# Dilated attention with tokens in parity order, in head-pair steps, and the values projected last

## What was changed

Within the dilated layer the query tokens are taken in two tiles, even and odd ones. Since the dilations of groups two and three are even, such a query tile meets only the key tile of its own parity there, so their k and v are laid out by parity too; group one keeps its two key tiles in natural order. A step is now one pair of heads and one query tile: per head 4 blocks (512 columns), with the two heads' matmuls taken in turns (partitions 0 to 63 and 64 to 127). All q and k of a half are projected first and v last, with the scores of steps 0 to 3 and the transposes of steps 0 and 1 among the units of v; units of the next projection stand in steps 6 and 7. The values of groups two and three are projected from x read by parity (a stride of two), and the output is put back into token order when it is evicted.

```diff
+DW = 4 * P
+STEPS = 2 * PAIRS
...
     for hh in range(2):
-        for g in range(NG if kind == "dil" else 1):
-            steps += [("q", hh, g), ("k", hh, g), ("v", hh, g)]
-        steps.append(("attn", hh, 0))
+        if kind == "dil":
+            steps += [(what, hh, g) for g in range(NG) for what in "qk"] + [("v", hh, g) for g in range(NG)]
+        else:
+            steps += [("q", hh, 0), ("k", hh, 0), ("v", hh, 0), ("attn", hh, 0)]
...
-def bank_of(kind, what, hh):
-
+def bank_of(kind, what, hh, g=0):
+
+    if kind == "dil":
+        return {"q": 6 if (hh, g) == (1, 0) else 0, "k": 2, "v": (6, 0, 2)[g]}[what]
...
+        xph, xpl = (v.rearrange("p k t m -> p k (t m)").rearrange("p k (w t) -> p k t w", t=NT) for v in (xh, xl))
+
+        def dil_o():
+
+            return ps[:, 2:4, :].rearrange("p b (c k w) -> p (b c) k w", c=2, k=NT)
+
+        def by_token(of):
+
+            return of.rearrange("p c t m -> p c (t m)").rearrange("p c (w k) -> p c k w", k=NT)
...
+                    if kind == "dil" and (what, g) != ("k", 0):
+                        ins = act.activation(dst.rearrange("p c (k w) -> p c k w", k=NT)[:, :, :, t * HD:(t + 1) * HD],
+                                             ps[:, 4 + t, :].rearrange("p (c w k) -> p c k w", c=4, k=NT), ACT.Copy)
+                    else:
+                        ins = act.activation(dst[:, 0:n, t * P:(t + 1) * P],
+                                             ps[:, 4 + t, 0:n * P].rearrange("p (c m) -> p c m", m=P), ACT.Copy)
...
+            def dil(i, u0):
+
+                def exps(hh, s):
+                    act.wait_ge(s_done.sem, s_done.at(i, hh, s))
+                    for m in range(2):
+                        n = 2 * s + m
+                        ins = act.activation(dsc[:, s % 3, m], dsc[:, s % 3, m], ACT.Exp, bias=nmx[:, 0, n:n + 1], scale=-1.0,
+                                             accum_out=nmx[:, 1, n:n + 1])
+                    ins.then_inc(e_done.sem, 1)
+
+                def evacuate(hh, s):
+                    act.wait_ge(t_ready.sem, t_ready.at("e", i, hh, s))
+                    act.activation(deT[:, s % 2], ps[:, 0:2, :], ACT.Copy).then_inc(eT_done.sem, 1)
+
+                def out_half(hh):
+                    act.wait_ge(acc_ready.sem, acc_ready.at("o", i, hh))
+                    if hh == 0:
+                        act.activation(by_token(o), dil_o(), ACT.Copy).then_inc(o_done.sem, 1)
+                    else:
+                        act.activation(by_token(xh[:, 4:8]), dil_o(), ACT.Copy).then_inc(th_done.sem, 1)
+                for hh in range(2):
+                    b = 36 * hh
...
+                    to(u0, b + 8)
+                    exps(hh, 0)
+                    to(u0, b + 10)
+                    exps(hh, 1)
+                    to(u0, b + 14)
+                    evacuate(hh, 0)
+                    exps(hh, 2)
+                    evacuate(hh, 1)
+                    to(u0, b + 16)
+                    for s in range(2, STEPS):
+                        if s + 1 < STEPS:
+                            exps(hh, s + 1)
+                        evacuate(hh, s)
+                        if (hh, s) == (1, 4):
+                            half0_out(i)
+                    if hh == 1:
+                        to(u0, b + 18)
+                    out_half(hh)
...
+            def dil(i, u0):
+
+                def scores(hh, s):
+                    dve.wait_ge(acc_ready.sem, acc_ready.at("z", i, hh, s))
+                    if s >= 3:
+                        dve.wait_ge(t_ready.sem, t_ready.at("e", i, hh, s - 3))
+                    mask = const("dil")[:, s % NT * DW:(s % NT + 1) * DW]
+                    for m in range(2):
+                        n = 2 * s + m
+                        ins = dve.tensor_tensor_reduce(dsc[:, s % 3, m], ps[:, 4 + 2 * (s % 2) + m, :], mask, -1.0, -NEG, ALU.add, ALU.min,
+                                                       nmx[:, 0, n:n + 1])
+                    ins.then_inc(s_done.sem, 1)
+
+                def normalize(hh, s):
+                    dve.wait_ge(e_done.sem, e_done.at(i, hh, s))
+                    own(dve.reciprocal(nmx[:, 3, 2 * s:2 * s + 2], nmx[:, 1, 2 * s:2 * s + 2]))
+                    for m in range(2):
+                        ins = dve.tensor_scalar(dsc[:, s % 3, m], dsc[:, s % 3, m], nmx[:, 3, 2 * s + m:2 * s + m + 1], None, ALU.mult)
+                    ins.then_inc(p_done.sem, 1)
+                for hh in range(2):
+                    b = 36 * hh
+                    for g in range(NG):
+                        for what in "qk":
+                            b += 4
+                            to(u0, b + 4)
+                            tokens("dil", what, i, hh, g)
+                    to(u0, b + 8)
+                    tokens("dil", "v", i, hh, 0)
+                    scores(hh, 0)
+                    to(u0, b + 10)
+                    scores(hh, 1)
+                    to(u0, b + 12)
+                    tokens("dil", "v", i, hh, 1)
+                    normalize(hh, 0)
+                    scores(hh, 2)
+                    to(u0, b + 14)
+                    normalize(hh, 1)
+                    tokens("dil", "v", i, hh, 2)
+                    scores(hh, 3)
+                    to(u0, b + 16)
+                    for s in range(2, STEPS):
+                        normalize(hh, s)
+                        if s + 2 < STEPS:
+                            scores(hh, s + 2)
+                        if (hh, s) == (1, 4):
+                            half0_out(i)
+                    if hh == 1:
+                        to(u0, b + 18)
+                dve.wait_ge(th_done.sem, th_done.at("o", i, 1))
+                dve.tensor_tensor(by_token(xl[:, 4:8]), dil_o(), by_token(xh[:, 4:8]).bitcast(F32), ALU.subtract).then_inc(tl_done.sem, 1)
...
+            def mix_dil(l, i):
+
+                def z(hh, s):
+                    if s >= 2:
+                        pe.wait_ge(s_done.sem, s_done.at(i, hh, s - 2))
+                    c, t = s // NT, s % NT
+                    own = slice(t * P, (t + 1) * P)
+                    for g, keys, at in ((0, slice(0, S), 0), (1, own, S), (2, own, S + P)):
+                        for m in range(2):
+                            pb = slice(HD * m, HD * (m + 1))
+                            ins = pe.matmul(ps[:, 4 + 2 * (s % 2) + m, at:at + keys.stop - keys.start], qT[pb, g, c, own], kT[pb, g, c, keys],
+                                            start=True, stop=True)
+                    ins.then_inc(acc_ready.sem, 1)
+
+                def tr(hh, s):
+                    pe.wait_ge(p_done.sem, p_done.at(i, hh, s))
+                    if s:
+                        pe.wait_ge(eT_done.sem, eT_done.at(i, hh, s - 1))
+                    for m in range(2):
+                        ins = transposes(dsc[:, s % 3, m], 4, m, s % NT)
+                    ins.then_inc(t_ready.sem, 1)
+
+                def av(hh, s):
+                    pe.wait_ge(eT_done.sem, eT_done.at(i, hh, s))
+                    c, t = s // NT, s % NT
+                    for n, (g, kb) in enumerate(((0, 0), (0, 1), (1, t), (2, t))):
+                        for m in range(2):
+                            d = slice((2 * c + m) * HD, (2 * c + m + 1) * HD)
+                            out_ = ps[HD * m:HD * (m + 1), 2 + c // 2, c % 2 * S + t * P:c % 2 * S + (t + 1) * P]
+                            ins = pe.matmul(out_, vv[:, g, kb, d], deT[:, s % 2, m, n * P:(n + 1) * P], start=n == 0, stop=n == 3)
+                    return ins
+                y = y_items(8, xh, xl)
+                for hh in range(2):
+                    copied = pending = None
+                    for g in range(NG):
+                        for what in "qk":
+                            items = col_items(bank_of("dil", what, hh, g), BLK)
+                            if (what, g) == ("q", 0):
+                                if hh == 0:
+                                    run(items, True, before=opening(i, 2))
+                            else:
+                                if (what, hh, g) == ("k", 1, 0):
+                                    pe.wait_ge(o_done.sem, o_done.at(i))
+                                if g and (what, hh, g) != ("q", 1, 1):
+                                    pe.wait_ge(tok_done.sem, tok_done.at(what, i, hh, g - 1))
+                                run(items[0:3], False)
+                                if copied:
+                                    pe.wait_ge(th_done.sem, th_done.at(*copied))
+                                head_t("dil", i, *pending)
+                                copied = pending[0], i, pending[1], pending[2]
+                                run(items[3:4], False)
+                            pending = what, hh, g
+                    v0, v1, v2 = (col_items(bank_of("dil", "v", hh, g), BLK, *((xph, xpl) if g else (xh, xl))) for g in range(NG))
+                    if hh == 1:
```

(99 more changed lines are left out.)

## The computation

```python
DIL_GROUPS = ((128, 1), (512, 4), (2048, 16))
def _dilated_mixer(x, w_in, w_out, cos, sin):
    h = (x @ w_in).reshape(bsz, S, len(DIL_GROUPS), 3, DIL_HEADS, DIL_HEAD_DIM)   # S 256, 16 heads of 64
    for gi, (win, dil) in enumerate(DIL_GROUPS):
        q = _rope(h[:, :, gi, 0], cos, sin)
        k = _rope(h[:, :, gi, 1], cos, sin)
        v = h[:, :, gi, 2]
        ...   # tokens strided by dil; softmax over keys at distance 0 to win // dil within a stride
        outs.append(o)
        lses.append(lse)
    w = jax.nn.softmax(jnp.stack(lses), axis=0)
    o = jnp.einsum('gbsh,gbshd->bshd', w, jnp.stack(outs))
    return o.reshape(bsz, S, DIL_HEADS * DIL_HEAD_DIM).astype(x.dtype) @ w_out
```

## The kernel as it stood

| | before |
|---|---|
| time, median of 3 runs | 2383.44 us |
| time of the profiled execution | 2383.86 us |
| its span, first to last instruction | 2381.9 us |
| TensorE busy | 2347.0 us (99%) |
| VectorE busy | 1319.1 us (55%) |
| ScalarE busy | 1111.0 us (47%) |
| share of TensorE in the chain of waits | 94% |
| mean granted TensorE clock | 0.979 |
| DMA, share of 16 engines | 51.4% |

### Its profile

How to read it: one execution, slowest core, us unless ns; L and a number is a source line. 1 busy time by engine, 2 the same in 40 slices (tenths; PEclk the granted TensorE clock), 3 DMA queues, 4 the chain that set the end, 5 groups by cost and what they waited for, 6 DMA issues and landing times.

```text
span 2381.9 us, 27412 instructions
## 1 busy us (share of the span) xinstructions
PE 2347.0 (99%) x11220; PEld 1926.5 (81%) x11220; DVE 1319.1 (55%) x1658; ACT 1111.0 (47%) x1411; POOL 18.1 (1%) x53
## 2 busy tenths in 40 slices
PE   8999999999999899999999999999999999999999
PEld 7888778888888578888888888788887888778887
DVE  5546355456547465456547656646546555446445
ACT  5444554445444554445444353445445544555443
POOL 0000000000000000000000000000000000000000
PEclk9999999999999689999999999999999999999999
DMA  8555346546554046546655524516554665426553
GB/s 291 176 192 170 96 146 216 186 146 230 186 194 153 34 134 216 181 146 230 194 186 168 182 66 151 168 63 206 186 186 152 220 192 161 151 91 219 195 171 117
DMA packets 212941, 401.57 MB, mean 169 GB/s; under 512 B 12368, under 2 KB 30928, under 8 KB 212688
## 3 DMA queue, kind: packets, MB, share of 16 engines
q1 hardware_dynamic: 212816, 399.83, 51.4%
HBM read 398.73 MB, written 1.05 MB: 168 GB/s over the span
## 4 chain that ended last, share of the span: by engine, by line
PE 94%; DVE 3%; ACT 2%; DMA 1%; issue 1%; SPq 0%; POOL 0%; ACTq 0%; DVEq 0%; POOLq 0%
PE ps L931 27%; PE ps L933 27%; PE ps L932 27%; PE ps L974 5%; PE ps L1060 2%; PE ps L1090 2%; DVE wl L669 1%; PE ps L1125 1%; PE ps L1114 1%; DMA raw<-in_ffn_w_in 1%; ACT wh L437 1%; PE ps L1117 0%; DMA raw<-in_swa_w_in 0%; PE ps L1126 0%; PE ps L1115 0%
## 5 line engine op out<-in xcount | busy, mean ns | idle before, releaser
L669 DVE TENSOR_TENSOR wl<-raw,wh 128x1024 fp32r<-128x1024 f32 x730 | 867.6, 1222 | 503.6 <-ACT wh L437 499.1
L437 ACT ACTIVATE wh<-raw 128x1024 fp32r<-128x1024 f32 x730 | 754.2, 1059 | 599.0 <-PE ps L933 414.6
L931 PE MATMUL ps<-wh,xh 128*128 128x512 f32 (+1 forms) x2320 | 886.6, 382 | 5.1 <-DVE xl L676 4.8
L933 PE MATMUL ps<-wh,xl 128*128 128x512 f32 (+1 forms) x2320 | 877.6, 378 | 0.0
L932 PE MATMUL ps<-wl,xh 128*128 128x512 f32 (+1 forms) x2320 | 877.5, 378 | 0.0
L931 PEld LDWEIGHTS ps<-wh,xh 128*128 128x128 f32 x2320 | 438.8, 189 | 86.1 <-DVE xl L676 6.5
L933 PEld LDWEIGHTS ps<-wh,xl 128*128 128x128 f32 x2320 | 438.4, 189 | 81.6
L932 PEld LDWEIGHTS ps<-wl,xh 128*128 128x128 f32 x2320 | 439.0, 189 | 78.2
L931 PE MATMUL ps<-wh,hth 128*128 128x512 f32 x736 | 289.3, 393 | 0.2 <-DVE htl L682 0.2
L933 PE MATMUL ps<-wh,htl 128*128 128x512 f32 x736 | 286.8, 390 | 0.0
L932 PE MATMUL ps<-wl,hth 128*128 128x512 f32 x736 | 286.5, 389 | 0.0
(11 more groups left out here) (78 smaller groups left out, 1067.4 us busy)
## 6 DMA issues: line engine op xcount, KB each, us to landing
raw<-in_ffn_w_in SPq DMA_DIRECT2D x352, 512.0 KB, 4.7
raw<-in_ffn_w_out SPq DMA_DIRECT2D x176, 512.0 KB, 4.4
raw<-in_dil_w_in SPq DMA_DIRECT2D x72, 512.0 KB, 4.4
raw<-in_sb_w_in SPq DMA_DIRECT2D x48, 512.0 KB, 4.3
raw<-in_ple_w_gate SPq DMA_DIRECT2D x32, 512.0 KB, 5.0
raw<-in_sb_w_out SPq DMA_DIRECT2D x16, 512.0 KB, 3.7
gb<-in_ln_g SPq DMA_DIRECT2D x12, 512.0 KB, 4.2
gb<-in_ln_b SPq DMA_DIRECT2D x12, 512.0 KB, 5.5
```

The costliest lines, as they stand in the source:

```text
L437: act.activation(wh[:, u % RING, :], raw[:, u % RAWS, :], ACT.Copy).then_inc(hi_done, 1)
L669: dve.tensor_tensor(wl[:, u % RING, :], raw[:, u % RAWS, :], wh[:, u % RING, :].bitcast(F32), ALU.subtract).then_inc(lo_done, 1)
L931: pe.matmul(out_, a_h, b_h, start=start, stop=False)
L933: return pe.matmul(out_, a_l, b_h, start=False, stop=stop)
```

## Forecast, written ahead of the run

TensorE was taken to bound the kernel, busy for 2347.0 of 2381.9 us. Entries 15 us plus steps about 27 gave 42 us less: 2342 us, range 2330 to 2362.

## Timing with the edit

Faster: a run takes 1.3% less time than it did.

The changed kernel takes 2350.23 us (median of 4 runs, 2346.51 to 2351.33) against 2382.65 us (median of 4, 2377.76 to 2383.95; three of them were on record before, and a fourth was taken beside the changed kernel): a ratio of 0.9865, 95% interval 0.9851 to 0.9878, or 32.4 us less.

What follows compares the result with a forecast made beforehand.

Steps and rivals of the forecast that it cites:

- two terms: Dilated layer's attention: 15 us less from the entries plus about 27 from the 16 steps, 42 us less in sum.
- TensorE sets the end: Whole kernel: TensorE is busy for 2347.0 of 2381.9 us, and 94% of the chain of waits is its own.
- A steady step falls from 5.40 to about 3.4 us: Dilated layer's attention: fewer blocks and overlapping array halves take away 24 to 32 us over 16 steps.
- for scores too: Scores alternating between row halves perhaps speed up as values do; held for likelier than not.
- The floor of 3.4: Steady step: ScalarE's two exponentials and one eviction need about 2.9 us, so about 3.4 us is the floor.
- upper end of 4.0 us a step: Steady step: TensorE then needs 3.1 to 4.0 us, against 5.40 before.
- the prediction's lower bound: Steady steps: the low end of the 24 to 32 us taken away over 16 steps.
- The entries shrink by 15 us: Starts of the two attention stretches: value projections among the first steps shrink 18 us to about 3.
- the 18 us of the entries: Attention stretches, about 104 us, beyond sixteen heads' 86.4: TensorE waits for first scores and exponentials, then runs at about half pace.
- A stride of two in x may bound the weight loads: Values of groups two and three: 192 weight loads at 0.15 us more each would add 29 us; slower 0.04.

## Looking back

### Why the prediction was right, and where it was wrong

The direction and the range held: 32.4 us less, 2350.2 us, where 42 less and 2342 were forecast, in a range of 2330 to 2362. The sum was made of two terms, and both were off, in opposite directions: the steps gave 9.5 us more than forecast and the rest some 20 less. That the total came within 9 us is in part luck. A step is the attention of two heads for one of two query tiles; there are 16. An entry is the start of the attention of one half of the heads; there are two. "Stretch" is the part from the dilated layer's opening transposes to the first transposes of hidden values behind it, 360.4 us before and 329.4 after.

**The main cause of the gain** is that matmuls of different halves of TensorE's array now stand next to each other and overlap. With the two heads' scores and values separated by other work, and all else kept, the kernel took 2386.5 us against 2350.2, more than before the change (ratio 1.0018); of these 36 us about 8 are the cost of cutting the work into more groups, and about 28 the lost overlap. With each head's scores, and each head's values, issued together, which leaves one switch between the halves in each, the kernel took 2362.5 us. With the heads separated eight value passes of one head took 1.02 us, and sixteen passes taken in turns between two heads also took 1.02. Less a fixed 0.15 us a group, that is 0.109 and 0.0545 us a pass; scores went from 0.85 to 0.43 ns a column likewise, with 0.20 us fixed. Transposes, which fill the whole array, take 0.109 us a pass too, so it is not that one head's values are slow: the turns make them faster than that. Turns also change the place in PSUM from one matmul to the next, and no run separates this from the halves. But the scores of one head went to a new place with each matmul before the change as well, in part in another bank, and took 0.85 ns a column; and the values of two heads in turns stay in one bank. Without overlap a step would take 1.94 + 1.02 + 1.89 = 4.85 us; it takes 3.12. So the overlap is worth 1.73 us a step, 27.7 us over 16 steps, and the eighth block instead of the ninth 5.40 - 4.85 = 0.55 us, 8.8 us. Both are estimates from group durations. The second is the block's price without overlap: a run that made the ninth block again on TensorE, with the halves in turns, lengthened the layer's stretch by 8.0 us, of which its groups were 5.4 and low clock behind a wait the rest.

The Trainium skill, "TensorEngine Tiling (Array Packing)", section "Overview", gives up to 2x where one dimension is 64 or less; this case's trace agrees, with 0.109 to 0.0545 us a pass in values and 0.85 to 0.43 ns a column in scores. The same page, "Key Properties" under "Tiling Modes", says that changing the tiling mode drains the engine, while going from tile to tile does not; the trace of the changed kernel fits that. Eight transposes between projection matmuls, both of which fill the array, took 0.87 us, which is 8 x 0.109 with nothing fixed; behind scores or values, which use half of it, the same eight took 1.02.

**Step by step.**
- *TensorE sets the end.* Right: the stretch fell by 31.0 us while VectorE's work in it fell by 5.2 us only, and adding work on TensorE alone lengthened a steady step.
- *A steady step falls from 5.40 to about 3.4 us, 27 us in all.* The mechanism was right, for scores too, where it was held for likelier than not. The size was too small: 3.12 us, 2.28 less, 36.5 us. The floor of 3.4 was ScalarE's 2.9 us with a margin added. Its durations do add up to 2.83 us, but they overlap: ScalarE was busy for 2.43 us of a step and idle for 0.70, so it sets no floor near 3.4. (At its own upper end of 4.0 us a step the prediction's lower bound would have been 22 us, not 24.)
- *The entries shrink by 15 us since value projections stand among the first steps.* This is the step that failed. The wait moved from the first scores and transposes to the transposes of step 2, and grew there: TensorE was idle for 3.35 us at each entry, against 1.68 and 2.90 before. The chain is off TensorE for 5.4 us, and for 5.3 us with the projections and splits put in front of the attention. That version took 2343.8 us, no slower and perhaps faster (ratio to before 0.9840, 0.9825 to 0.9855, against 0.9865, 0.9851 to 0.9878). What the prediction left out is that VectorE and ScalarE split the weights of the coming units among these same steps; moving two splits to later steps only moved the wait (2356.1 us). It also read the 18 us of the entries before as mostly waiting, while TensorE was idle there for 4.6 us and about 10 were low clock.
- *Not foreseen:* at the layer's end TensorE runs out of work. It waits 3.9 us for the next x and then runs at half pace until 1584.7 us; before, it had no wait there. Three of the eight output units moved into the attention, which is the likely reason, but no run put them back; the next x also stood behind weight splits that waited for a transfer, 4.70 us in the chain, and no run changed that. Placing two splits between the two token tiles there changed nothing (2349.4 us). And in the second attention, from 1541.9 to 1546.1 us in the chain, the conversion of the first half's output (1.06 us on ScalarE, 1.23 on VectorE) opened a wait of the same kind, with TensorE idle for 2.2 us.
- *A stride of two in x may bound the weight loads.* It did not: they took 193 ns instead of 188, and 24 such matmuls in a row ran at 0.233 us each. At 0.227 for the others that is 1.2 us over 192.

The account of the stretch: the steps give 36.5 us and 31.0 remain, so 5.5 went back where 15 more were expected. Idle time rose by 8.5 us. Against that stands less time at half pace: in the two attention stretches of the kernel before the granted clock was 0.93 over 49.6 us and 0.88 over 54.7 (about 10 us lost, by an estimate that takes the missing share of the clock as lost time), and as changed 0.87 in 1525 to 1550 us and 0.93 in 1575 to 1600 (about 5). That leaves some 2 us given back, the strided units among them, which are not split further.

### What to carry to other kernels

Where two heads of 64 share TensorE, issue their matmuls in turns, scores by row half and values by column half, and with nothing else between them: here that halved the time of a pass in both, and by the estimate above it was worth three times what the saved block was. Once TensorE's step comes down near to what ScalarE needs (here 3.12 us against 2.43), a piece of other work that is longer than the room left (here a split of 1.06 us) opens a wait wherever among the steps it stands. Check a filler that is to cover a wait against the engines that prepare the filler, and against the place that it is taken from.

### What the runs showed of the hardware that was not expected

- Even one switch between halves overlaps, by the durations in the chain: scores of two heads one after the other took 1.61 us, against 2.14 apart and 1.08 in turns; values 1.51, against 2.04 and 1.02.
- A change between matmuls that use half of the array and matmuls that fill it costs by itself; a change between transposes and projections, which both fill it, did not. A group's fixed share, from groups of two sizes, was 0.15 us for values, 0.20 for scores, and 0.15 for transposes behind either. In the chain of the changed kernel the first projection matmul (L1064) behind scores (L1331) took 0.43 instead of 0.23 us, while behind transposes (L1107) it took 0.24, and the eight transposes 0.87 instead of 1.02:

```profile
1370.55 1.08 PE ps L1331 x12
1371.63 0.43 PE ps L1064
...
1384.30 0.87 PE ps L1107 x8
1385.17 0.24 PE ps L1064
```

- Whether TensorE runs at full pace or at half pace, the lower of its clock's two levels (1.2 and 2.4 GHz), behind a wait of nearly the same length differed: behind an idle time of 3.35 and 3.34 us the first entry ran at full pace as changed (1.09, 1.02, 1.08 us) and at half pace with the ninth block added (1.97, 2.33, 2.07). Over 1390 to 1400 us, with TensorE busy for 6.66 us in both, the granted clock was 1.00 and 0.66. No run here isolates what tips it.
